# Expert result rows stored from ACT's queue instead of SP's, and a reordered joint between the layers

## The chip, the cores and the metric

The kernel runs on one core of one Trainium2 chip. The metric is device time in microseconds of one launch, as the median of several runs; one more execution was taken with the profiler, and all rows below are from it. Engines: PE (TensorE, matmuls and transposes), DVE (VectorE), ACT (ScalarE), POOL (GpSimd) and SP (SyncE, here only an issuer of DMAs). SP and ACT can each issue DMAs into a queue of their own; POOL issues the indirect ones.

## The reference

One inference step of a two-layer diffusion backbone for 128 context tokens and 512 latent tokens (640 rows of 1024), in float32. Each layer is

```
h  = RMSNorm(x) * (1 + scale1) + shift1
x += gate1 * (sum of four gated attention and convolution branches) @ w_out
h2 = RMSNorm(x) * (1 + scale2) + shift2
x += gate2 * HierMoE(h2)          # top 1 of 4 groups, then top 2 of 4 experts in it
```

and a final RMSNorm follows. An expert is `silu(h2 @ w1[:, :256]) * (h2 @ w1[:, 256:])`, times `w2`; its weights are 2 MB (`w1`, 1024 x 512) and 1 MB (`w2`, 256 x 1024). There are 16 experts, and each token's row goes through two of them with a weight for each. Outputs are the normed rows of both token groups and the context's keys and values. Only the mixture of experts (MoE) of each layer, and what lies between it and the next layer or the end, is touched by the change.

## The kernel before, in words

The program is written engine by engine (`block.sync`, `block.tensor`, `block.scalar`, `block.gpsimd`, `block.vector`); within an engine the order is the order of the text, and engines meet through counted semaphores (`x.wait_ge(sem, n)`, `.then_inc(sem, n)`). Nothing is reordered by a planner. Every float32 product is done as three float16 products (high by high, high by low, low by high), so each weight block is loaded as float32, cast to a high half by ACT and subtracted into a low half by DVE (in the expert stage) or POOL.

**The expert stage.** The 1280 pairs of token row and expert are sorted into chunks of 128 rows, one expert each; 17 chunks run in the profiled data. For chunk `c` with buffer `j = c % 2`:

- SP loads three blocks of 1 MB: `w1` in two parts (`q` 0 and 1) and `w2` (`q` 2), by `load_early` (experts known from the start) and `load_next` (L783). A load waits until the low half of the block that used its buffer before has been made (`mw_lo`, `mw_lo2`).
- POOL gathers the chunk's 128 rows from `h2_rows` by an indirect DMA (L1962).
- PE turns the rows (`turn_rows`, L1325), ACT casts them (`rows_high`, L1814) and DVE makes the low half (`rows_low`, L2790).
- PE multiplies by `w1` (`gate_up`, L445), ACT takes `silu` (L1820), DVE multiplies (L2796), PE turns the product (`turn_act`, L1348), ACT scales and casts it (`act_high`, L1826), DVE makes its low half (`act_low`, L2800).
- PE multiplies by `w2` (`down`, L445) into one pair of PSUM banks that all chunks share. ACT copies them into one of two staging buffers `ybuf[j]` (`rows_back`, L1833). This copy waits until the store of chunk `c - 2` out of the same buffer has landed (`y_out[j]`), and the next `down` waits for the copy (`my_ready`).
- SP stores `ybuf[j]` (512 KB) into rows `128 c` of `y_rows` in DRAM (`store`, L840).

Chunks 0 to 9 are unrolled, then come a loop over pairs of chunks (`Fori`) and three unrolled ones at the end. ACT's order for each chunk is `act_high`, three casts of weight blocks (`part_early` or `part_high`, L1786) around `rows_high` and `silu`, then `rows_back`. At the end of layer 0's stage SP also loads the first weight blocks of layer 1 (`ada_load`, `in_load`), ACT computes `lam_exps` (L1522) from what DVE's `params` made, and PE takes two products with layer 1's `w_ada` (`ada_unit`, L963, and `ada_turn`, L945).

**The joint.** POOL waits until all stores have landed and gathers, for each of the 5 tiles of 128 tokens, the two result rows of every token into `cga` and `cgb` (L1996). For tile 0 to 4: ACT scales the gathered rows by their weight ("scale columns", L1885 and L1886), DVE (tiles 0 and 1, `combined`, L2850) or POOL (tiles 2 to 4, L2002) adds the two, PE turns the sum (`turn_rows_back`, L1426), DVE adds it to `x` (`added`, L2859). Behind layer 0, ACT then squares the tile (`square_tile`, L1475) and PE sums the squares with eight products against ones (`sum_tile`, L918); from the sums comes the norm of layer 1. `modulation` on DVE makes layer 1's `gs` (L2148). Behind layer 1 (the closing joint) PE turns the tile back (`turn_final`, L1436), ACT squares it and takes a root (L1892, L1895), DVE writes the normed rows (`final_rows`, L2866 and L2870) and SP stores them.

Idle products (`idle(n)`, L995) are float32 products of ones by ones into a bank that nobody reads; each shows as two matmuls of 128x256. They stand ahead of the joint (10) and behind each tile's step (6, then 3 each).

Of the kernel before, what the change touches and what calls it, by code (L numbers as in the profile page):

```python
# [14 lines left out]
ds = bass.ds  # L15

P = 128
LAYERS = 2
# [64 lines left out]
def build(nc, t):  # L83
    ctx = ExitStack()
    with ctx:
# [507 lines left out]
        def _(sp):  # L593
# [54 lines left out]
            for l in range(LAYERS):  # L648
# [183 lines left out]
                        sp.wait_ge(mw_lo2.sem, past + (c - 1))  # L832
                    load(ds(e, 1), j, q)

                sp.wait_ge(*filled(0, CHUNKS * 16))

                def store(c, j, row):

                    sp.wait_ge(my_ready.sem, past + (c + 2))
                    sp.dma_start(t["y_rows"][ds(row, P), :] if not isinstance(row, int) else t["y_rows"][row:row + P, :],  # L840
                                 ybuf[j]).then_inc(y_out[j].sem, 16)

                for c in range(10):
                    if c < 8:
                        load_early(c + 5, 1)
                        if c:
                            load_early(c + 4, 2)
                    elif c == 8:
                        load_early(12, 2)
                    else:  # L850
                        load_next(13, 1, 0, 13)
                    store(c, c % 2, P * c)
                    if c < 7:
                        load_early(c + 6, 0)
                    elif c > 7:
                        load_next(c + 5, 0, c % 2, c + 5)
                with sp.Fori(5, p) as i:
                    for n in range(2):
                        load_next(i * 2 + (4 + n), 1, 1 - n, i * 2 + (4 + n))
                        load_next(i * 2 + (3 + n), 2, n, i * 2 + (3 + n))  # L860
                        store(i * 2 + n, n, i * (2 * P) + n * P)
                        load_next(i * 2 + (5 + n), 0, n, i * 2 + (5 + n))
                load_next(p * 2 + 4, 1, 1, p * 2 + 4)
                load_next(p * 2 + 3, 2, 0, p * 2 + 3)
                store(p * 2, 0, p * (2 * P))
                load_next(p * 2 + 4, 2, 1, p * 2 + 4)
                store(p * 2 + 1, 1, p * (2 * P) + P)
                if ahead:
                    for n in range(2):
                        sp.wait_ge(mw_lo.sem, past * 2 + (p * 4 + (7 + n)))  # L870
# [3 lines left out]
                    for u in range(2):  # L874
                        sp.wait_ge(mw_lo.sem, past * 2 + (p * 4 + (9 + u)))
                        in_load(l + 1, u)
                for c in range(3):
                    store(p * 2 + (c + 2), c % 2, p * (2 * P) + (c + 2) * P)
                    if c == 0:
                        sp.wait_ge(mw_lo2.sem, past + (p * 2 + 5))  # L880
                        if ahead:
                            ada_load(l + 1, 7)
                        else:
                            sp.dma_start(gfrow, t["final_norm_g"].rearrange("(o n) -> o n", o=1).partition_broadcast(P)
                                         ).then_inc(gfin_in.sem, 16)
                if ahead:
                    late_load(l + 1)

# [9 lines left out]
        def _(pe):  # L898
# [112 lines left out]
            for l in range(LAYERS):  # L1011
# [401 lines left out]
                    ada_turn(l + 1, 3)  # L1413
                else:
                    pe.wait_ge(my_ready.sem, past + (p * 2 + 6))
                idle(10)

                def turn_rows_back(tile):

# [20 lines left out]
                for step in range(TILES + 1):  # L1440
                    if step < TILES:
                        turn_rows_back(step)
                    if step >= 1:
                        if ahead:
                            sum_tile(l + 1, step - 1)
                        else:
                            turn_final(step - 1)
                    if step < TILES:
                        if step:
                            idle(3, 2 * ((step - 1) % 2))  # L1450
                        else:
                            idle(6)


        @block.scalar
        def _(act):
# [72 lines left out]
            for l in range(LAYERS):  # L1529
# [299 lines left out]
                def rows_back(c, j, ci):  # L1829

                    act.wait_ge(my_done.sem, past + (c + 2))
                    act.wait_ge(y_out[j].sem, (ran if j else b) * 16 + (ci * 16 + 16))
                    act.copy(ybuf[j], PS[:, 3, :]).then_inc(my_ready.sem, 1)  # L1833

                rows_high(0, 0, True)
                rows_high(1, 1, True)
                silu(0, 0, True)
                part_early(2, 0)
                for c in range(10):
                    act_high(c, c % 2)  # L1840
                    part_early(c + 2, 1)
                    if c:
                        part_early(c + 1, 2)
                    rows_high(c + 2, c % 2)
                    silu(c + 1, 1 - c % 2)
                    part_early(c + 3, 0)
                    rows_back(c, c % 2, c // 2)
                act.wait_ge(started.sem, 1)
                act.wait_ge(*route_ready(l, 1))
                p = pairs_now(act)  # L1850
                with act.Fori(5, p + 1) as i:
                    for n in range(2):
                        c, j = i * 2 + (1 + n), 1 - n
                        act_high(i * 2 + n, n)
                        part_high(i * 2 + (2 + n), 1, n, 1 - n, i + n)
                        part_high(c, 2, j, n, i)
                        rows_high(i * 2 + (2 + n), n)
                        silu(c, j)
                        part_high(i * 2 + (3 + n), 0, j, n, i + 1)
                        rows_back(i * 2 + n, n, i)  # L1860
                act_high(p * 2 + 2, 0)
                part_high(p * 2 + 4, 1, 0, 1, p + 1)
                part_high(p * 2 + 3, 2, 1, 0, p + 1)
                rows_high(p * 2 + 4, 0)
                silu(p * 2 + 3, 1)
                rows_back(p * 2 + 2, 0, p + 1)
                act_high(p * 2 + 3, 1)
                part_high(p * 2 + 4, 2, 0, 1, p + 1)
                silu(p * 2 + 4, 0)
                rows_back(p * 2 + 3, 1, p + 1)  # L1870
                act_high(p * 2 + 4, 0)
                if ahead:
                    lam_exps(l + 1)
                rows_back(p * 2 + 4, 0, p + 2)
                act.activation(stat[:, 2, 15:16], epsc[:, :], ACT.Sqrt)
                if ahead:
                    for u in range(2):
# [3 lines left out]
                for step in range(TILES + 4):  # L1881
                    if step < TILES:
# [1 line left out]
                        if step >= 2:  # L1884
                            act.mul(cgb[:, step, :], cgb[:, step, :], rcol[:, 6, step:step + 1])  # L1885
                        act.mul(cga[:, step, :], cga[:, step, :], rcol[:, 5, step:step + 1]).then_inc(ca_ready.sem, 1)  # L1886
                    if ahead and 0 <= step - 2 < TILES:
                        square_tile(l + 1, step - 2)
                    if not ahead and 0 <= step - 2 < TILES:
                        tile = step - 2  # L1890
                        act.wait_ge(*yf_done(0, tile + 1))
                        act.activation(sqy[:, tile % 2, :], PS[:, 2 + tile % 2, :], ACT.Square,  # L1892
                                       accum_out=stat[:, 2, tile:tile + 1]).then_inc(sq_ready.sem, 1)
# [115 lines left out]
        def _(dve):  # L2009
# [179 lines left out]
            for l in range(LAYERS):  # L2189
# [684 lines left out]
                if l + 1 < LAYERS:  # L2874
# [2 lines left out]
                        band_add(l + 1, g)  # L2877
                    lam_last(l + 1)
                dve.drain()
                for step in range(TILES + 2):  # L2880
                    if step < 2:
                        combined(step)
                    if 0 <= step - 1 < TILES:
                        added(step - 1)
                    if l + 1 < LAYERS and step == 4:
                        modulation(l + 1, 0)
                    if l + 1 == LAYERS and 0 <= step - 2 < TILES:
                        final_rows(step - 2)

# [60 lines left out]
```

## Time and profile before

| | us |
|---|---|
| median of 3 runs (lowest, highest) | 1789.45 (1785.05, 1790.92) |
| profiled execution, device time | 1784.39 |
| its span, first to last instruction | 1782.5 |
| PE busy | 1628.8 (91%) |
| DVE busy | 1171.2 (66%) |
| ACT busy | 891.7 (50%) |
| chain that ended last, share of PE | 67% |
| chain, share of DMA `y_rows<-scratch` (the stores) | 3% |
| chain, share of DMA `arena<-in_moe_w` (expert weights) | 2% |

A busy share is over the whole span, and the stages differ. The chain is followed back from the last instruction, at each step to what released it. In the rows below, times are from the span's start; layer 0's expert stage ends near 885 us and layer 1's near 1745 us. PEclk is TensorE's granted clock, 1.00 for 2.4 GHz and 0.50 for 1.2 GHz. A row of SPq or ACTq is the issue of a DMA, not its transfer; a row of DMA in the chain is the time from issue to landing.

### The profile page before, as it was taken

What the parts mean: (1) busy time and instruction counts of PE and PEld (TensorE: products, weight loads), DVE (VectorE), ACT (ScalarE), POOL (GpSimd) and SP (SyncE); (2) the same over time, 40 slices, a digit from 0 to 9 for tenths busy, and PEclk for the clock granted to TensorE, in tenths of its full rate; (3) what the DMA queues carried; (4) which work ended last, traced back from release to release, by engine and by line L of the source; (5) the groups of instructions that cost most, each with busy time, mean ns of one, the idle gap of its engine ahead of it and who ended that gap; (6) DMA issues with size and microseconds to landing.
All of it is one profiled execution on the core that took longest, in us unless ns stands there. A gap on an engine that the chain in (4) does not pass through costs nothing.

```text
span 1782.5 us, 33888 instructions
## 1 busy us (share of the span) xinstructions
PE 1628.8 (91%) x13289; PEld 1103.4 (62%) x13289; DVE 1171.2 (66%) x1877; ACT 891.7 (50%) x1477; POOL 474.4 (27%) x434
## 2 busy tenths in 40 slices
PE   5899989999999996999889999899999899879995
PEld 3478766777765565544466887667766655645444
DVE  4495354777734847898656926477774375589974
ACT  3322555666642122787643226466665411348874
POOL 0223243112222212224043314321222412212214
PEclk8999999999999998999989999999999999999998
DMA  9565445532135566899945552232223376379985
GB/s 321 191 213 181 151 133 198 199 122 78 58 126 193 187 213 234 295 405 407 339 174 170 187 180 90 81 105 78 74 75 105 104 257 229 128 282 404 405 315 201
DMA packets 191627, 351.49 MB, mean 197 GB/s; under 512 B 15795, under 2 KB 99314, under 8 KB 191218
## 3 DMA queue, kind: packets, MB, share of 16 engines
q1 hardware_dynamic: 182005, 320.17, 50.9%
q0 software_dynamic: 7776, 28.32, 4.3%
q8 instruction: 105, 1.72, 0.4%
q10 hardware_dynamic: 1693, 0.89, 0.2%
q14 instruction: 48, 0.39, 0.1%
HBM read 288.32 MB, written 61.01 MB: 196 GB/s over the span
## 4 chain that ended last, share of the span: by engine, by line
PE 67%; DVE 12%; DMA 7%; ACT 6%; issue 5%; DVEq 2%; SPq 1%; POOL 1%; ACTq 0%; POOLq 0%
PE PS L445 40%; PE PS L452 12%; PE PS L1193 3%; PE PS L1177 3%; DMA y_rows<-scratch 3%; PE PS L963 2%; DMA arena<-in_moe_w 2%; DVE arena L2591 2%; PE PS L928 1%; PE PS L945 1%; ACT arena L1617 1%; SPq L783 1%; DVE arena L2790 1%; PE PS L1325 1%; DMA hpart<-y_rows,wulo 1%
## 5 line engine op out<-in xcount | busy, mean ns | idle before, releaser
L1909 POOL TENSOR_TENSOR wlo<-wf,whi 128x256 f16<-128x256 f32 (+1 forms) x276 | 294.3, 1101 | 848.9 <-ACT whi L1533 797.5
L445 PE MATMUL PS<-hpart,whi 128*128 128x320 f16 x2048 | 423.1, 300 | 19.0 <-ACT arena L1617 17.8
L445 PE MATMUL PS<-hpart,wlo 128*128 128x320 f16 x1024 | 306.4, 299 | 0.0
L445 PEld LDWEIGHTS PS<-hpart,whi 128*128 128x128 f16 x2048 | 190.0, 98 | 108.6 <-issue 39.7
L445 PE MATMUL PS<-whi,hpart 128*128 128x256 f16 (+1 forms) x1280 | 203.2, 268 | 3.6 <-DVE scratch L2215 3.6
L445 PE MATMUL PS<-wlo,hpart 128*128 128x256 f16 (+1 forms) x640 | 169.3, 268 | 0.0
L445 PE MATMUL PS<-arena 128*128 128x64 f16 (+1 forms) x1944 | 163.0, 235 | 2.6 <-DVE arena L2790 2.6
L2397 DVE TENSOR_REDUCE stat<-PS 128x1 f32<-128x640 f32 (+1 forms) x160 | 110.6, 712 | 80.2 <-PE PS L1177 77.6
L1617 ACT ACTIVATE arena<-PS,pcol 128x320 f32<-128x320 f32 x128 | 67.5, 527 | 167.3 <-PE PS L445 162.2
L452 PE MATMUL PS<-hpart,whi 128*128 128x128 f16 (+1 forms) x768 | 139.0, 304 | 12.4 <-DVE hpart L2072 10.8
L2225 DVE SCALAR_TENSOR_TENSOR scratch<-scratch,cw 128x655 f32<-128x655 f32 x120 | 138.8, 1198 | 4.8 <-issue 0.4
L445 PEld LDWEIGHTS PS<-whi,hpart 128*128 128x128 f16 x1280 | 122.9, 98 | 28.6 <-issue 16.1
L445 PEld LDWEIGHTS PS<-arena 128*128 128x128 f16 x1944 | 102.7, 98 | 49.5 <-issue 4.8
L1707 ACT ACTIVATE scratch<-PS,stat 128x640 f32<-128x640 f32 (+1 forms) x160 | 113.0, 709 | 39.2 <-DVE stat L2397 38.5
L1533 ACT CAST whi<-wf 128x1024 f16<-128x1024 f32 (+1 forms) x84 | 109.8, 1307 | 33.3 <-PE PS L452 16.0
L445 PEld LDWEIGHTS PS<-hpart,wlo 128*128 128x128 f16 x1024 | 100.2, 98 | 39.2
L2382 DVE TENSOR_TENSOR arena<-PS,arena 128x640 f16<-128x640 f32 (+1 forms) x120 | 85.5, 713 | 49.4 <-ACT arena L1726 46.3
L452 PEld LDWEIGHTS PS<-hpart,whi 128*128 128x128 f16 x768 | 67.6, 99 | 61.0 <-issue 13.1
L1726 ACT CAST arena<-PS 128x640 f16<-128x640 f32 (+1 forms) x120 | 72.8, 607 | 57.0 <-PE PS L1193 56.9
L1580 ACT COPY arena<-PS 128x256 f32<-128x256 f32 (+1 forms) x80 | 28.8, 360 | 143.4 <-PE PS L445 143.4
L2591 DVE TENSOR_TENSOR arena<-arena 128x2048 f16<-128x2048 f32 x40 | 95.4, 2385 | 7.3 <-ACT arena L1786 6.9
L445 PE MATMUL PS<-arena,scratch 128*128 128x512 f16 x408 | 93.6, 379 | 2.9 <-DVE scratch L2800 2.9
(374 smaller groups left out, 2944.5 us busy)
## 6 DMA issues: line engine op xcount, KB each, us to landing
arena<-in_moe_w SPq DMA_DIRECT2D x56, 1024.0 KB, 13.4
arena<-in_w_ada SPq DMA_DIRECT2D x48, 1024.0 KB, 7.9
wf<-in_w_gate SPq DMA_DIRECT2D x32, 1024.0 KB, 6.1
wf<-in_moe_w SPq DMA_DIRECT2D x28, 1024.0 KB, 13.6
g_rows<-arena SPq DMA_DIRECT2D x128, 160.0 KB, 1.8
wf<-in_w_in SPq DMA_DIRECT2D x18, 1024.0 KB, 9.5
y_rows<-scratch SPq DMA_DIRECT2D x34, 512.0 KB
arena<-g_rows SPq DMA_DIRECT2D x24, 640.0 KB, 4.8
```

The lines of the kernel that those rows point to most:

```text
L445: ins = pe.matmul(out, st, mv, start=first and n == 0, stop=last and n == 2)
L452: ins = pe.matmul(pr(pair)[:, a:b], st, mv[:, a:b], start=first and n == 0, stop=last and n == 2)
L1177: ins = pe.matmul(pr(m % 2)[:, a:b], (qThi, qThi, qTlo)[n][q], (kThi, kTlo, kThi)[n][k], start=n == 0, stop=n == 2)
L1533: return act.copy(whi[j][:, a:b] if dst is None else dst, wf[j][:, a:b])
L1617: act.activation(sg(n), bank(7, 320), ACT.Tanh, scale=0.5, bias=pcol[:, PC_BG + u % 4 * 8 + d:PC_BG + u % 4 * 8 + d + 1]).then_inc(g_ready ...
L1707: act.activation(ex[:, m % 4, 0:nk], pr(m % 2)[:, 0:nk], ACT.Exp, bias=stat[:, 0, m:m + 1], accum_out=stat[:, 1, m:m + 1]).then_inc(ex_rea ...
L1726: act.copy(pthi[:, hd % 2, 0:nk], pr(2)[:, 0:nk]).then_inc(pt_hi.sem, 1)
L1909: ins = pool.tensor_tensor(lo[:, a:b], wf[j][:, a:b], hi[:, a:b], ALU.subtract)
L2225: ins = dve.scalar_tensor_tensor(out=zacc[:, c, :], in0=zpad[:, c, k:k + NZ], scalar=cw[:, c, k:k + 1], in1=zacc[:, c, :], op0=ALU.mult, o ...
L2382: dve.tensor_tensor(ptlo[:, hd % 2, 0:nk], pr(2)[:, 0:nk], pthi[:, hd % 2, 0:nk], ALU.subtract).then_inc(pt_ready.sem, 1)
L2397: dve.tensor_reduce(stat[:, 0, m:m + 1], pr(m % 2)[:, 0:nk], AX_X, ALU.max, negate=True).then_inc(mx_ready.sem, 1)
L2591: dve.tensor_tensor(mwlo[3 * j + q], mwf[3 * slot + q], mwhi[3 * j + q], ALU.subtract).then_inc((mw_lo2 if q == 2 else mw_lo).sem, 1)
```

## The change

Five edits, in the order of the text:

1. SP's function `store` and its calls go, with the wait for `filled` (that `y_rows` was written once with finite numbers). ACT gets the same `store`, called right behind each `rows_back`; it waits for its own copy (`my_ready`) and issues the DMA. The `filled` wait now stands ahead of ACT's first `rows_high`.
2. PE's ten idle products ahead of the joint stay only behind the last layer.
3. In both joints, of the idle products behind each tile's step (6 behind the first, 3 behind each of the others) 2 behind the first remain.
4. ACT's squares come one step later: in step `s` it scales tile `s`, then squares tile `s - 3` instead of `s - 2`.
5. DVE's `modulation` for layer 1 moves from the middle of the joint (between the additions of tiles 2 and 3 on one side and of tile 4 on the other) to ahead of it.

```diff
@@ block.sync @@
-                sp.wait_ge(*filled(0, CHUNKS * 16))
-
-                def store(c, j, row):
-
-                    sp.wait_ge(my_ready.sem, past + (c + 2))
-                    sp.dma_start(t["y_rows"][ds(row, P), :] if not isinstance(row, int) else t["y_rows"][row:row + P, :],
-                                 ybuf[j]).then_inc(y_out[j].sem, 16)
...
-                    store(c, c % 2, P * c)
...
-                for c in range(3):
-                    store(p * 2 + (c + 2), c % 2, p * (2 * P) + (c + 2) * P)
-                    if c == 0:
-                        sp.wait_ge(mw_lo2.sem, past + (p * 2 + 5))
-                        if ahead:
-                            ada_load(l + 1, 7)
...
+                sp.wait_ge(mw_lo2.sem, past + (p * 2 + 5))
+                if ahead:
+                    ada_load(l + 1, 7)
...
@@ block.tensor @@
-                idle(10)
+                if not ahead:
+                    idle(10)
...
-                    if step < TILES:
-                        if step:
-                            idle(3, 2 * ((step - 1) % 2))
-                        else:
-                            idle(6)
+                    if step == 0:
+                        idle(2)
@@ block.scalar @@
+                def store(c, j, row):
+
+                    act.wait_ge(my_ready.sem, past + (c + 2))
+                    act.dma_start(t["y_rows"][ds(row, P), :] if not isinstance(row, int) else t["y_rows"][row:row + P, :],
+                                  ybuf[j]).then_inc(y_out[j].sem, 16)
+
+                act.wait_ge(*filled(0, CHUNKS * 16))
                 rows_high(0, 0, True)
...
                     rows_back(c, c % 2, c // 2)
+                    store(c, c % 2, P * c)
...
                 rows_back(p * 2 + 4, 0, p + 2)
+                store(p * 2 + 4, 0, p * (2 * P) + 4 * P)
...
-                    if ahead and 0 <= step - 2 < TILES:
-                        square_tile(l + 1, step - 2)
-                    if not ahead and 0 <= step - 2 < TILES:
-                        tile = step - 2
+                    if ahead and 0 <= step - 3 < TILES:
+                        square_tile(l + 1, step - 3)
+                    if not ahead and 0 <= step - 3 < TILES:
+                        tile = step - 3
...
@@ block.vector @@
                 dve.drain()
+                if l + 1 < LAYERS:
+                    modulation(l + 1, 0)
                 for step in range(TILES + 2):
...
-                    if l + 1 < LAYERS and step == 4:
-                        modulation(l + 1, 0)
```

## Rows read from the trace of the kernel before

**Rows 1.** Stretch, layer 0 experts: us, busy (count) by engine, PEclk, DMA share, GB/s

```profile
830.00:850.00 20.00, 19.26 (x100) 9.98 (x99) 18.55 (x14) 17.81 (x15) 6.83 (x4) 1.00 1.04 407
```

**Rows 2.** Waits of ACT, layer 0 expert stage: us in total, times, longest

```profile
ACT scratch L1833 <- DMA y_rows<-scratch: 13.0, 6, 2.6
```

**Rows 3.** Timeline of ACT, result copies: start, us, instruction [idle before <-releaser]

```profile
777.18 1.01 ACT L1833 COPY scratch<-PS 128x1024 f32<-128x1024 f32 x1 [1.93 <-DMA y_rows<-scratch]
787.49 1.01 ACT L1833 COPY scratch<-PS 128x1024 f32<-128x1024 f32 x1 [2.44 <-DMA y_rows<-scratch]
...
1597.99 1.01 ACT L1833 COPY scratch<-PS 128x1024 f32<-128x1024 f32 x1 [0.50 <-PE PS L445]
1598.90 0.39 ACT L1826 ACTIVATE scratch<-PS 128x256 f16<-128x256 f32 x1
1616.12 1.01 ACT L1833 COPY scratch<-PS 128x1024 f32<-128x1024 f32 x1 [0.49 <-PE PS L445]
```

**Rows 4.** Timeline of DVE, then of PE, layer 1 expert stage

```profile
1601.11 2.29 DVE L2591 TENSOR_TENSOR wlo<-wf,whi 128x2048 f16<-128x2048 f32 x1 [0.96 <-ACT whi L1786]
...
1607.20 0.39 PE L445 MATMUL PS<-whi,arena 128*128 128x512 f16 x1 [0.24 <-DVE arena L2790]
```

**Rows 5.** Timeline of ACT's DMA issues, then SP's, at the kernel's start

```profile
8.03 0.46 ACTq L572 DMA_DIRECT2D arena<-in_c_wuq  x1
8.52 1.42 ACTq L572 DMA_DIRECT2D arena<-in_c_wukv  x1
...
7.44 5.98 SPq L611 DMA_DIRECT2D arena<-in_w_ada  x1
```

**Rows 6.** Chain of waits, layer 0, its last weight load: start, us, what

```profile
844.96 15.39 DMA arena<-in_moe_w
```

**Rows 7.** Timeline of SP, layer 0: the first store issued behind that load

```profile
849.49 1.21 SPq L840 DMA_DIRECT2D y_rows<-scratch  x1
```

**Rows 8.** DMA issues, layer 0 expert stage: count, median us to landing

```profile
arena<-h_rows,wulo POOLq DMA_INDIRECT x17, 8.0
```

**Rows 9.** Timeline of ACT, layer 1: a cast that waited for its load

```profile
1717.11 1.90 ACT L1786 CAST arena<-wf 128x2048 f16<-128x2048 f32 x1 [1.62 <-DMA wf<-in_moe_w]
```

**Rows 10.** Timeline of ACT, layer 0: the stage's end

```profile
879.27 0.20 ACT L1522 ACTIVATE lamt<-lamt 128x2 f32<-128x2 f32 x1 [2.14 <-DVE lamt L2120]
880.43 1.01 ACT L1833 COPY scratch<-PS 128x1024 f32<-128x1024 f32 x1 [0.96 <-DMA y_rows<-scratch]
```

**Rows 11.** Chain of waits, the last store of layer 0, then of layer 1

```profile
881.63 3.69 DMA y_rows<-scratch
...
1742.39 2.58 DMA y_rows<-scratch
```

**Rows 12.** Timeline of PE in the layers' joint: turns, idle products, last sum

```profile
905.89 1.91 PE L1426 MATMUL PS<-ident,scratch 128*128 128x128 f32 x8
909.66 1.54 PE L995 MATMUL PS<-ones 128*128 128x256 f32 x6
911.04 1.04 PE L1426 MATMUL PS<-ident,scratch 128*128 128x128 f32 x8
...
919.83 1.95 PE L918 MATMUL PS<-ones,arena 128*128 128x1 f32 x16 [0.71 <-ACT arena L1475]
```

**Rows 13.** Timeline of ACT, then of DVE, in the layers' joint

```profile
901.14 1.04 ACT L1475 ACTIVATE arena<-xT 128x1024 f32<-128x1024 f32 x1
...
903.17 1.13 ACT L1886 ACTIVATE arena<-arena,wuhi 128x1024 f32<-128x1024 f32 x1
...
914.69 1.93 DVE L2148 SCALAR_TENSOR_TENSOR gs<-ada,pcol 128x16 f32<-128x16 f32 x1
```

**Rows 14.** Stretch of the layers' joint, columns as in group 1

```profile
906.00:908.00 2.00, 2.00 (x12) 2.00 (x10) 0.16 (x1) 1.34 (x2) 0.80 (x2) 0.50 0.00 0
```

**Rows 15.** Timeline of DVE in the closing joint

```profile
1763.91 1.28 DVE L2870 SCALAR_TENSOR_TENSOR arena<-PS,stat,arena 128x1024 f32<-128x1024 f32 x1
1765.11 2.15 DVE L2859 SCALAR_TENSOR_TENSOR xT<-PS,ada,xT 128x128 f32<-128x128 f32 x8
```

More of the change, by code:

```diff
@@ L860, in _ @@
                         load_next(i * 2 + (3 + n), 2, n, i * 2 + (3 + n))
-                        store(i * 2 + n, n, i * (2 * P) + n * P)
                         load_next(i * 2 + (5 + n), 0, n, i * 2 + (5 + n))
@@ L864, in _ @@
                 load_next(p * 2 + 3, 2, 0, p * 2 + 3)
-                store(p * 2, 0, p * (2 * P))
                 load_next(p * 2 + 4, 2, 1, p * 2 + 4)
-                store(p * 2 + 1, 1, p * (2 * P) + P)
                 if ahead:
@@ L876, in _ @@
                         in_load(l + 1, u)
-                for c in range(3):
-                    store(p * 2 + (c + 2), c % 2, p * (2 * P) + (c + 2) * P)
-                    if c == 0:
-                        sp.wait_ge(mw_lo2.sem, past + (p * 2 + 5))
-                        if ahead:
-                            ada_load(l + 1, 7)
-                        else:
-                            sp.dma_start(gfrow, t["final_norm_g"].rearrange("(o n) -> o n", o=1).partition_broadcast(P)
-                                         ).then_inc(gfin_in.sem, 16)
+                sp.wait_ge(mw_lo2.sem, past + (p * 2 + 5))
+                if ahead:
+                    ada_load(l + 1, 7)
+                else:
+                    sp.dma_start(gfrow, t["final_norm_g"].rearrange("(o n) -> o n", o=1).partition_broadcast(P)
+                                 ).then_inc(gfin_in.sem, 16)
                 if ahead:
@@ L1447, in _ @@
                             turn_final(step - 1)
-                    if step < TILES:
-                        if step:
-                            idle(3, 2 * ((step - 1) % 2))
-                        else:
-                            idle(6)
+                    if step == 0:
+                        idle(2)
         @block.scalar
@@ L1860, in _ @@
                         rows_back(i * 2 + n, n, i)
+                        store(i * 2 + n, n, i * (2 * P) + n * P)
                 act_high(p * 2 + 2, 0)
@@ L1866, in _ @@
                 rows_back(p * 2 + 2, 0, p + 1)
+                store(p * 2 + 2, 0, p * (2 * P) + 2 * P)
                 act_high(p * 2 + 3, 1)
@@ L1870, in _ @@
                 rows_back(p * 2 + 3, 1, p + 1)
+                store(p * 2 + 3, 1, p * (2 * P) + 3 * P)
                 act_high(p * 2 + 4, 0)
```

## The prediction

> **What bounds the kernel now.** I read the page first: PE is busy 91% of the span and the chain that ended last is two thirds PE. The change touches none of the long matmul phases, only the two expert stages (one per layer) and the two joints behind them, so everything below is read there. I took the views in this order: the stretches (who is full), the waits of ACT, the timelines of ACT, DVE, PE and SP, and the chain.
>
> In the expert stage of layer 0 the DMA engines are full: share 1.04 and 407 GB/s, with PE at 19.26 of 20 us and DVE at 18.55 [rows 1]. So three things stand close together: bytes, PE, and the loop that feeds PE. ACT loses 13.0 us there in six waits for a result store to land, before it may overwrite the staging buffer (`rows_back`, L1833) [rows 2]. In layer 0's middle two copies are 787.49 - 777.18 = 10.31 us apart, each with such a wait; in layer 1, without them, two chunks take 1616.12 - 1597.99 = 18.13 us, 9.07 each [rows 3].
>
> The loop behind the 9.07 runs through ACT: copy of chunk c, `act_high`, casts, then DVE's subtraction, which waited 0.96 us for ACT, then PE's next gate product, which waited 0.24 us for DVE [rows 4]. It closes over two chunks. ACT has gaps, but not at this place: `act_high` starts 0.91 us after the copy's start, 0.10 before the copy has ended [rows 3].
>
> **The change, part by part.**
>
> *ACT's price for a store.* The store now stands between copy and `act_high`. It waits for the copy's end (the overlap of 0.10 goes), is handed over (0.03, the gap between two issues) and issued: 0.46 to 1.42 us for a load issued by ACT [rows 5]. I take 0.46: 18 of the 19 issues in that stretch are like this row (0.25 to 0.53), also those made while SP's own issue was held for 5.98 us [rows 5]. So 0.6 us per store, with 1.57 as the upper end; below 0.46 nothing speaks for. Queued behind it on ACT are `act_high`, two casts, `rows_high` and `silu`, on which DVE and then PE wait.
>
> *Body of layer 1.* Six loops of two chunks (chunks 0 to 12) times 0.6 is 3.6 us. Near the end the casts wait for loads, one for 1.62 us [rows 9]: that much lateness costs nothing. Left: 2.0 us (0 if the loads give more room; 6 x 1.57 - 1.6 = 7.8 at the upper price).
>
> *What the stores do to the loads.* SP's queue is served in order: the last weight load of the chain takes 15.39 us from issue to landing [rows 6], and the store issued after it, at 849.49 [rows 7], stands behind it. From ACT's queue that store and half the next get in ahead of the load. A store is 512 KB, 1.29 us at 407 GB/s: 1.5 of them make the load 1.9 us late (0 if order stays as it is; 2.6 for two). I take 1.9 because the gathers, which have a queue of their own, land in 8.0 us in the same full stretch [rows 8]. In layer 1 this lies beside the 2.0 us of the loop, not on top of it.
> The Trainium skill, page "DMA: Bandwidth & Descriptors", section "Queues, rings and completion order", says that each DMA engine takes turns between the queues that have work. The 8.0 against 15.39 us agrees. By that rule the 1.9 stands; if all queues formed one line it would be 0.
>
> *SP without the stores.* 17 waits and issues per layer go from SP, ahead of `load_early` and `load_next`. With DMA at 1.04 of its time, an earlier issue only makes the line longer. I take 0; cover gone, it would be worth what the first rival says.
>
> *End of layer 0's stage.* ACT's last copy waited 0.96 us for a store [rows 10]. That goes, but next on ACT is late: `act_high` of the last chunk comes 0.6 later, so DVE's parameters for layer 1 and `lam_exps` behind them move from 879.27 to 879.87, and the copy starts at 880.07 instead of 880.43: -0.36. The last store took 3.69 us behind layer 1's loads and takes 2.58 on an empty queue [rows 11]: -1.11. With the load's +1.9: +0.4 for layer 0 (-1.5 to +3.5).
>
> *End of layer 1's stage.* No store wait to lose; `act_high` of the last chunk is 0.6 later and nothing covers it. Layer 1 together: +2.6 (0.6 to 9.4).
>
> *Joint of the layers.* Before, the last sum of squares ends at 919.83 + 1.95 = 921.78 [rows 12]. The idle products behind each sum (1.54 us a group, four of them) go, and so does the `gs` step of 1.93 us between DVE's last two additions [rows 13], which moves under DVE's idle time before the first gather. The square of tile 0, at 901.14, now comes behind tile 3's two products, which ended at 904.30 [rows 13]; with it out of their way they can end up to 1.04 sooner, as far as tile 3's gather lets them: I put 903.6. Then the square (1.04) ends at 904.65, its sum (1.95) at 906.6. From there PE alternates three turns and two sums: 3 x 1.91 + 2 x 1.95 = 9.6, to 916.2; the last addition (2.15, [rows 15]), square and sum add 5.1: 921.4, a gain of 0.4. That is with turns at 1.2 GHz. At 2.4 GHz a turn takes 1.04 [rows 12] and the same steps end at 918.9, -2.8. I take the slow value: between 906 and 908 the granted clock was 0.50 although idle products stood on both sides of tile 0's sum [rows 14], so without them I expect no better. Other end: products not sooner at all, +0.6. The ten idle products ahead of the joint stand in PE's waiting time; their cost is nothing, and losing them slows the first turn to 1.91, which ends before DVE, busy combining tile 1, needs it.
>
> *Closing joint.* DVE is back to back there: final rows 1.28, addition 2.15, with no gap at 1765.11 [rows 15]. Eight idle products fewer (1.54/6 each) would give 2.05 at most; the square one tile later holds the final rows of tile 0 back by at most one product of 1.13. PE is not the limit, so I take +0.2.
>
> **The sum.** +0.4 - 0.4 + 2.6 + 0.2 = +2.8 us on the profiled execution's 1784.39 (span 1782.5, 1.9 around it): 1787.2. The median of the runs shown, 1789.45, lies 5.06 above it, so 1792. About 0.3% (5.4 us) is what a measurement can tell from no change; the forecast is within it.
>
> **Rivals.**
>
> *Faster: the store waits were worth their price.* If layer 0's 10.31 us per chunk comes from the waits and not from the bytes, five chunks return to 9.07: -6.2, and no load is made late: -6.2 - 0.36 - 1.11 = -7.7 for layer 0, sum -5.3, 1784; with the joint at full clock 1782. For it: 13.0 us of waits, and stores in the chain. Against: 407 GB/s at a share of 1.04 while they wait.
> The Trainium skill, same page, section "Issuing engines are not separate DMA queues", says that DMAs of all issuers run on the same engines, and more issuers save only issue time. The full share agrees. By that rule this gain is 0 and 1792 stays.
>
> *Slower: ACT's issue is dear.* At 1.42 us the price is 1.57: layer 1 +9.4, layer 0 +1.9 + 0.6 - 0.15 = +2.35, sum +11.5, 1801. It decides once 7 x price - 1.6 passes 5.2, that is from about 1.0 us per store. For it: the one dear issue of the 19, made beside a full SP queue. Against: the other 18.
>
> *Joint at full clock.* -2.8 for -0.4: 1790. For it: after 909.66 turns take 1.04. Against: [rows 14].
>
> *The stores land no sooner.* Then layer 0 keeps its wait and the loads their order: 0 - 0.4 + 2.6 + 0.2 = +2.4, 1792 again.
>
> **Chances.** Forecast 0.38 (own range 1788 to 1797), dear issue 0.20, waits worth their price 0.24, joint at full clock 0.13, no sooner 0.05. Slower: 0.06 of the forecast and 0.19 of the dear issue, 0.25. Faster: 0.15 of the second rival's 0.24 and 0.01 of the joint's, 0.16. Same: 0.59. The range, 1782 to 1800, reaches the fast end of the one rival and most of the other.
>
> **What would show it.** ACT's store issues near 0.46 us and `act_high` some 1.5 us after the copy's start: the price. No wait of L1833 for a store, and stores landing in 3 to 4 us: the queue. Two chunks in layer 1 taking 18.7 us: the loop. DMA still full while layer 0's chunks come no faster on average: the bytes. Clock 0.5 through the joint and its last sum some 0.4 us earlier against the gather's start. Wrong would be: layer 0's stage shorter by more than 3 us, or two chunks of layer 1 still at 18.1.

## The result, and the profile after

The changed kernel took 1800.56 us in the median of four runs (1799.22 to 1803.57), the kernel before 1788.34 in the runs beside it: a ratio of 1.0069 (95% interval 1.0050 to 1.0087), 12.2 us slower. The prediction was 1792 with a range of 1782 to 1800; the time lies just outside it. The profiled execution of after spans 1797.4 us, 14.9 more than before.

The span can be cut at five events that each kernel has: the first gate product of an expert stage (PE), POOL's step in front of the joint's gathers, the end of the last sum of squares, and the same two in layer 1. In the timelines they stand at 715.43, 885.54, 921.78, 1583.48 and 1745.18 us before, and at 714.88, 889.64, 931.36, 1591.87 and 1759.02 after.

| part | before | after | change | predicted |
|---|---|---|---|---|
| up to the first expert stage | 715.43 | 714.88 | -0.55 | 0 |
| expert stage of layer 0, up to the gathers | 170.11 | 174.76 | +4.65 | +0.4 |
| joint of the layers, up to the last sum | 36.24 | 41.72 | +5.48 | -0.4 |
| layer 1 up to its experts | 661.70 | 660.51 | -1.19 | 0 |
| expert stage of layer 1, up to the gathers | 161.70 | 167.15 | +5.45 | +2.6 |
| closing joint | 37.32 | 38.38 | +1.06 | +0.2 |

The timeline of ACT in the changed kernel (start, us, instruction, idle time before it and its releaser) answers to [rows 3] and [rows 9]. L1818 is the copy of a result, L1823 the issue of its store, L1811 `act_high`, L1771 a weight cast.

```profile
827.49 1.90 ACT L1771 CAST whi<-arena 128x2048 f16<-128x2048 f32 x1 [3.57 <-DMA arena<-in_moe_w]
...
884.78 1.01 ACT L1818 COPY scratch<-PS 128x1024 f32<-128x1024 f32 x1 [1.51 <-PE PS L445]
...
1607.38 1.01 ACT L1818 COPY scratch<-PS 128x1024 f32<-128x1024 f32 x1 [0.51 <-PE PS L445]
1608.42 0.35 ACTq L1823 DMA_DIRECT2D y_rows<-scratch  x1
1608.87 0.38 ACT L1811 ACTIVATE scratch<-PS 128x256 f16<-128x256 f32 x1 [0.48 <-ACT scratch L1818]
...
1626.09 1.01 ACT L1818 COPY scratch<-PS 128x1024 f32<-128x1024 f32 x1 [0.49 <-PE PS L445]
```

`act_high` now starts 1.49 us after the copy's start, where it was 0.91 [rows 3]: a price of 0.58 per store, of which the issue is 0.35. Two chunks of layer 1 take 1626.09 - 1607.38 = 18.71 us; they took 18.13 [rows 3]. No copy of the expert stages waits for a store any more, but a cast of layer 0 waits 3.57 us for a weight load.

The timeline of PE, changed kernel: L445 is the `down` product of the last chunk of layer 0, L905 the sum of squares of one tile (the last row holds two).

```profile
880.15 4.45 PE L445 MATMUL PS<-arena,scratch 128*128 128x512 f16 x12 [1.90 <-DVE scratch L2797]
...
909.04 3.58 PE L905 MATMUL PS<-ones,arena 128*128 128x1 f32 x16 [3.85 <-ACT arena L1460]
...
914.22 3.41 PE L905 MATMUL PS<-ones,arena 128*128 128x1 f32 x16
...
919.23 3.41 PE L905 MATMUL PS<-ones,arena 128*128 128x1 f32 x16
...
924.24 7.12 PE L905 MATMUL PS<-ones,arena 128*128 128x1 f32 x32
```

The last sum before took 1.95 us [rows 12]. Each sum is now near twice that. The stretches of the changed kernel, with the columns of [rows 1] (the third number from the right is the granted clock), say why: 0.50, TensorE's lower level, through the whole row of sums.

```profile
904.00:908.00 4.00, 1.18 (x7) 0.95 (x5) 3.38 (x14) 3.63 (x5) 2.39 (x2) 0.90 0.87 332
912.00:916.00 4.00, 4.00 (x21) 4.00 (x21) 1.54 (x6) 0.01 (x1) 1.43 (x1) 0.50 0.01 2
928.00:932.00 4.00, 3.36 (x16) 3.27 (x16) 0.23 (x2) 0.27 (x1) 0.00 (x0) 0.50 0.00 0
```

And the sums are on the path. The chain of waits of the changed kernel (start, us, what) goes from the last store over the gathers into them:

```profile
885.96 3.47 DMA y_rows<-scratch
...
909.04 3.58 PE PS L905 x16
912.61 1.81 PE PS L1414 x8
914.42 3.21 PE PS L905 x16
917.63 1.81 PE PS L1414 x8
```

### The profile page after: what moved, and what is told of

Its sections match the earlier page's. It is cut to its first block, busy times and chain, and to the rows that moved or that the text cites. A ratio compares the mean times of both kernels' runs of the same rounds, so it can differ in the third digit from the quotient of the medians.

```text
span 1797.4 us, 33715 instructions
## 1 busy us (share of the span) xinstructions
PE 1631.8 (91%) x13205; PEld 1102.3 (61%) x13205; DVE 1169.2 (65%) x1877; ACT 892.3 (50%) x1477; POOL 471.0 (26%) x434
## 4 chain that ended last, share of the span: by engine, by line
PE 68%; DVE 12%; ACT 7%; issue 5%; DMA 4%; DVEq 2%; POOL 1%; SPq 1%; ACTq 0%; POOLq 0%
PE PS L445 41%; PE PS L452 12%; PE PS L1180 3%; PE PS L1164 3%; PE PS L950 2%; DMA arena<-in_moe_w 2%; DVE arena L2588 2%; PE PS L915 1%; PE PS L932 1%; ACT arena L1771 1%; ACT scratch L1818 1%; ACT arena L1602 1%; DVE arena L2787 1%; PE PS L905 1%; PE PS L1312 1%
## 5 line engine op out<-in xcount | busy, mean ns | idle before, releaser
L445 PE MATMUL PS<-hpart,whi 128*128 128x320 f16 x2048 | 423.4, 300 | 19.0 <-ACT arena L1602 17.8
L445 PE MATMUL PS<-hpart,wlo 128*128 128x320 f16 x1024 | 306.5, 299 | 0.0
L445 PEld LDWEIGHTS PS<-hpart,whi 128*128 128x128 f16 x2048 | 190.1, 98 | 108.6 <-issue 39.7
L445 PE MATMUL PS<-whi,hpart 128*128 128x256 f16 (+1 forms) x1280 | 203.2, 268 | 3.6 <-DVE scratch L2212 3.6
L445 PE MATMUL PS<-wlo,hpart 128*128 128x256 f16 (+1 forms) x640 | 169.3, 268 | 0.0
L445 PE MATMUL PS<-arena 128*128 128x64 f16 (+1 forms) x1944 | 164.4, 236 | 2.5 <-DVE arena L2787 2.5
L445 PEld LDWEIGHTS PS<-whi,hpart 128*128 128x128 f16 x1280 | 123.0, 98 | 28.6 <-issue 16.1
L445 PEld LDWEIGHTS PS<-arena 128*128 128x128 f16 x1944 | 103.1, 98 | 50.7 <-issue 6.6
L445 PEld LDWEIGHTS PS<-hpart,wlo 128*128 128x128 f16 x1024 | 100.3, 98 | 39.3
L445 PE MATMUL PS<-arena,scratch 128*128 128x512 f16 x408 | 95.3, 384 | 4.3 <-DVE scratch L2797 4.3
```

What stands on the lines that cost most here:

```text
L445: ins = pe.matmul(out, st, mv, start=first and n == 0, stop=last and n == 2)
```

## The experiments

Theory: the store's price in ACT's loop and the half clock in the joint make the loss. Rivals: stores that get ahead of the loads make it, and in the joint the order of the squares. The kernel after was timed as told above; the others in three groups, each beside the kernel before (medians 1788.24, 1787.31, 1786.86). Parts as in the table above, from one profile each:

| kernel | ratio (95% interval) | stage 0 | joint | stage 1 | closing |
|---|---|---|---|---|---|
| before | 1 | 170.11 | 36.24 | 161.70 | 37.32 |
| after | 1.0069 (1.0050 to 1.0087) | 174.76 | 41.72 | 167.15 | 38.38 |
| joints_alone | 1.0018 (1.0003 to 1.0032) | 169.54 | 41.71 | 161.60 | 38.55 |
| store_alone | 1.0067 (1.0045 to 1.0088) | 173.51 | 43.66 | 169.33 | 38.57 |
| idle_back | 1.0063 (1.0041 to 1.0085) | 175.03 | 41.48 | 167.66 | 37.37 |
| store_late | 1.0043 (1.0027 to 1.0058) | 171.48 | 44.02 | 163.30 | 38.29 |
| before_again | one run | 169.84 | 38.25 | 162.00 | 38.19 |
| mod_early | 0.9994 (0.9983 to 1.0006) | 169.12 | 37.90 | 162.50 | 38.60 |
| warm_joint | 0.9987 (0.9976 to 0.9999) | 170.94 | 35.36 | 162.76 | 38.56 |
| idle_few | 0.9995 (0.9985 to 1.0004) | 169.85 | 39.99 | 162.41 | 36.71 |
| square_late | 1.0037 (1.0023 to 1.0051) | 170.05 | 45.78 | 162.30 | 37.77 |
| after_square_back | 1.0053 (1.0037 to 1.0068) | 174.28 | 37.76 | 167.22 | 38.76 |
| warm_start | 0.9998 (0.9987 to 1.0009) | 170.19 | 35.94 | 162.95 | 38.71 |

### The two halves of the change

joints_alone: only the edits of idle products, squares and modulation, stores on SP as before.

```diff
+                if not ahead:
                     idle(10)
...
+                    if step == 0:
+                        idle(2)
...
+                    if ahead and 0 <= step - 3 < TILES:
+                        square_tile(l + 1, step - 3)
...
+                if l + 1 < LAYERS:
+                    modulation(l + 1, 0)
```

> The kernel before with the edits of the two joints alone (idle products, square one tile later, modulation ahead); the stores stay on SP. From the trace of the changed kernel: joint of the layers +5.5 us, closing joint +1.0. Theory 'half clock': the sums of squares take 3.4 to 3.6 us instead of 1.95 here too, about +6.5, 1795 us. Rival 'the joint was slow only because the stores had shifted the work ahead of it': sums at 1.95, +0.5, 1789.

1790.86 us. Its joint is that of the changed kernel to 0.01 us, so it is slow without any moved store. The first sum, in its timeline of PE:

```profile
906.22 3.57 PE L918 MATMUL PS<-ones,arena 128*128 128x1 f32 x16 [4.66 <-ACT arena L1473]
```

But the time is only 2.6 us above before, not 6.5. The parts of one profile do not add up to medians: the first profile of before was one of its faster executions, see before_again.

store_alone: only the stores moved.

```diff
-                    store(c, c % 2, P * c)
...
                     rows_back(c, c % 2, c // 2)
+                    store(c, c % 2, P * c)
```

> The kernel before with the stores on ACT's queue alone; both joints as before. Theory: the expert stages carry their part by themselves: layer 0 +4.1 us up to the gathers, layer 1 +5.5, together +8 to +9.6, 1797 us, and the sums take 1.95 again. Rival 'the loss of layer 0 needs the missing idle products or the moved work': under +6, 1794 or less.

1799.71 us, 11.5 above before and more than was expected: the stores alone cost about as much as the whole change. Both stages carry their part. The sums, expected at full clock again, were not (timeline of PE):

```profile
879.29 2.76 PE L445 MATMUL PS<-arena,scratch 128*128 128x512 f16 x12 [1.91 <-DVE scratch L2799]
...
906.20 3.58 PE L905 MATMUL PS<-ones,arena 128*128 128x1 f32 x16 [3.90 <-ACT arena L1462]
...
914.04 3.41 PE L905 MATMUL PS<-ones,arena 128*128 128x1 f32 x16
...
921.72 1.91 PE L905 MATMUL PS<-ones,arena 128*128 128x1 f32 x16
```

All idle products are there, yet the first two sums run at the lower level, behind a wait of 3.90 us. So the clock can drop here with no idle product missing. The joint takes 43.66 us, 5.4 to 7.4 more than in the two profiles of before, without one of the joint's edits. (Part of the wait is new: in this kernel, idle_back and store_late DVE's first additions start 1.75 to 1.99 us late, behind the second turn. What holds them is not shown. In after and after_square_back they start at once, so this does not explain the joint of the changed kernel.)

### Where the store stands

store_late: the store of a chunk is issued ahead of the next `silu` instead of behind its copy; joints as before.

```diff
                         rows_high(i * 2 + (2 + n), n)
+                        store(i * 2 + (n - 1), 1 - n, i * (2 * P) + (n - 1) * P)
                         silu(c, j)
                         part_high(i * 2 + (3 + n), 0, j, n, i + 1)
                         rows_back(i * 2 + n, n, i)
-                        store(i * 2 + n, n, i * (2 * P) + n * P)
```

> The stores on ACT's queue, but each issued some 4.5 us later, ahead of the next silu, where ACT waits 0.9 us for PE; joints as before. Theory 'price between copy and act_high': two chunks of layer 1 back at 18.1 us (18.7 in the changed kernel), its stage 5 us shorter, layer 0 2 to 4 us shorter; 1788 to 1790 us. Rival 'stores ahead of the loads': layer 0 stays 4 us longer than before, 1792 to 1793 us.

Timeline of ACT, layer 1 (copy L1820, `act_high` L1813, store L1825):

```profile
1606.43 1.01 ACT L1820 COPY scratch<-PS 128x1024 f32<-128x1024 f32 x1 [0.51 <-PE PS L445]
1607.34 0.39 ACT L1813 ACTIVATE scratch<-PS 128x256 f16<-128x256 f32 x1
...
1610.68 0.35 ACTq L1825 DMA_DIRECT2D y_rows<-scratch  x1
...
1624.56 1.01 ACT L1820 COPY scratch<-PS 128x1024 f32<-128x1024 f32 x1 [0.49 <-PE PS L445]
```

The same issue, made 3.2 us later while ACT still runs a weight cast, costs nothing: two chunks take 18.13 us again. Over all profiles, stage 0 takes 169.95 us (mean of 8) with the stores on SP, 174.40 (mean of 4) with the store behind the copy and 171.48 here; stage 1 162.28, 167.84 and 163.30. So of the +4.4 and +5.6 that the stores cost, 2.9 and 4.5 are the place between copy and `act_high` (store_late has one profile); 1.5 and 1.0 remain. Cut at the starts of the 17 result copies of a stage, with the same means (us):

| | layer 0, 1st to 16th | 16th to last | layer 1, 1st to 16th | 16th to last |
|---|---|---|---|---|
| stores on SP | 143.70 | 5.98 | 138.48 | 4.76 |
| behind the copy | 147.14 | 6.75 | 142.18 | 6.31 |
| store_late | 146.20 | 4.89 | 140.04 | 4.76 |

Between the first and the 16th copy of layer 0, 2.5 of the 3.4 us stay when the store moves, and there the rival holds: the stores get ahead of the loads. DMA issues between 720 and 865 us (count, KB, median us from issue to landing, of those whose landing the profile has), in before_again and then here:

```profile
arena<-in_moe_w SPq DMA_DIRECT2D x21, 1024.0 KB, 14.9
y_rows<-scratch SPq DMA_DIRECT2D x14, 512.0 KB, 13.7
```

```profile
arena<-in_moe_w SPq DMA_DIRECT2D x21, 1024.0 KB, 17.8
y_rows<-scratch ACTq DMA_DIRECT2D x14, 512.0 KB, 6.9
```

All eight profiles with the stores on SP have 14.9 to 15.6 us for these loads; after, idle_back, after_square_back and store_late have 17.5 to 18.3.

Of the place's share, 1.9 us in layer 0 and 1.5 in layer 1 lie at the last chunk. There the store delays `act_high`, and PE waits longer ahead of the last `down`: 1.90 us in layer 0 instead of 1.20, 2.41 in layer 1 instead of 1.71. In three of the four kernels with the store behind the copy the clock then fell on this product in layer 0 (4.41 to 4.45 us), in two of the four in layer 1 (4.45); with the shorter wait it took 2.76 in all nine others. In the kernel before (timeline of PE, layer 0):

```profile
876.35 2.76 PE L445 MATMUL PS<-arena,scratch 128*128 128x512 f16 x12 [1.20 <-DVE scratch L2800]
```

ACT's waits in layer 0, in store_late (us in total, times, longest):

```profile
ACT whi L1773 <- DMA arena<-in_moe_w: 7.1, 3, 4.1
ACT arena L1773 <- DMA arena<-in_moe_w: 5.2, 4, 1.9
```

With the three shorter groups of this view ACT waits 14.1 us for weight loads, against 4.2 in the kernel before, whose 13.0 us of waits for stores [rows 2] are gone. One wait has become another. The eighth copy stands 63.75 us behind the first, against 67.31 before, so 3.6 us were won; over the nine chunks behind it 4.8 are lost again. The median, 1794.15, is above what the stages explain: its joint was again a slow one, 44.02.

The Trainium skill, page "DMA: Bandwidth & Descriptors", section "Issuing engines are not separate DMA queues", says that the DMAs of all issuers run on the same DMA engines and that more issuers only save issue time. That they share the engines agrees with the exchange of 13.0 us of store waits for 9.9 of load waits. That only issue time changes does not agree: from ACT's queue the stores landed in 6.9 us instead of 13.7, and the loads in 17.8 instead of 14.9.

### The joint

idle_back: the changed kernel with all idle products back.

```diff
-                if not ahead:
-                    idle(10)
+                idle(10)
...
-                    if step == 0:
-                        idle(2)
+                    if step < TILES:
+                        if step:
+                            idle(3, 2 * ((step - 1) % 2))
+                        else:
+                            idle(6)
```

> The changed kernel with the idle products of both joints put back; the square one tile later and the modulation ahead stay. Theory 'half clock': sums back at 1.95, joint of the layers 4 to 6 us shorter, 1795 us. Rival 'order' (the joint is long because the square of tile 0 comes behind the products of tile 3): the joint stays at 41.7 us from the first gather step to the end of the last sum, 1800 us within 1.5.

1798.95 us, the rival's side. The joint is 0.24 us shorter. Timeline of PE:

```profile
909.19 3.58 PE L905 MATMUL PS<-ones,arena 128*128 128x1 f32 x16 [4.98 <-ACT arena L1462]
...
917.03 1.94 PE L905 MATMUL PS<-ones,arena 128*128 128x1 f32 x16
```

The later sums are at full clock, but the first is not, behind a wait of 4.98 us, and the idle products take their own time. The theory fell in this form: idle products put back do not shorten the joint.

before_again: the kernel before, profiled once more.

> The kernel before, unchanged, for a second profile of it. The first profile had a mean clock of 0.978 and 36.2 us from the start of the gathers to the last sum of squares; of the 19 runs of this kernel that were timed, clocks lie between 0.971 and 0.979 and spans between 1778 and 1791 us. Theory 'the joint of the kernel before is at half clock in some executions': at a clock near 0.973 two or more sums take 3.4 us or more and the joint 40 us or more. Rival 'its joint is always like the first profile': 36.2 within 0.5, and the span differs elsewhere.

Timeline of PE:

```profile
902.10 3.57 PE L918 MATMUL PS<-ones,arena 128*128 128x1 f32 x16 [2.32 <-ACT arena L1475]
...
909.30 1.84 PE L918 MATMUL PS<-ones,arena 128*128 128x1 f32 x16
```

Neither: one slow sum, not two, and 38.25 us. The first sum stood behind a wait of 2.32 us here and ran at the lower level; in the first profile it stood behind one of 2.04 and ran at full clock (1.95 us), and the clock fell behind it, to 0.50 between 905 and 908 us [rows 14]. So the joint of before goes either way, and the profile that the prediction read was one of the good ones.

mod_early, idle_few and square_late each make one of the three joint edits on the kernel before. First the modulation:

```diff
+                if l + 1 < LAYERS:
+                    modulation(l + 1, 0)
                 for step in range(TILES + 2):
...
-                    if l + 1 < LAYERS and step == 4:
-                        modulation(l + 1, 0)
```

> The kernel before with the modulation ahead of the joint alone; stores, squares and idle products as before. It takes up to 2.2 us of DVE from between the last two additions, of which PE's turn covers all but 0.5. Theory: -0.5 to -1, 1787 us, not told from no change. Rival 'DVE's step stood on the path in full': -2, 1786.

1786.67 us, no difference that can be told. Then the idle products:

```diff
-                idle(10)
+                if not ahead:
+                    idle(10)
...
+                    if step == 0:
+                        idle(2)
```

> The kernel before with fewer idle products alone (both joints), squares and modulation as before. Theory 'half clock': all sums at 3.4 to 3.6 us, joint of the layers 41 us, 1791 us, like the joints' edits together (1790.9). Rival 'the square one tile later costs, not the idle products': 1788, no change.

1786.01 us: no loss. All sums are at the lower level, as the theory has it; timeline of PE:

```profile
901.28 3.58 PE L918 MATMUL PS<-ones,arena 128*128 128x1 f32 x16 [2.10 <-ACT arena L1473]
...
920.75 3.57 PE L918 MATMUL PS<-ones,arena 128*128 128x1 f32 x16 [0.85 <-ACT arena L1473]
```

The joint is 1.7 to 3.8 us longer than in the two profiles of before, the closing joint 0.6 to 1.5 shorter. Slow sums without idle products between them cost little more than fast ones with them: the two joints together took 0.3 to 3.1 us more than in the two profiles of before, and the median shows no loss.

And the squares (the closing joint's likewise):

```diff
-                    if ahead and 0 <= step - 2 < TILES:
-                        square_tile(l + 1, step - 2)
+                    if ahead and 0 <= step - 3 < TILES:
+                        square_tile(l + 1, step - 3)
```

> The kernel before with the squares one tile later alone (both joints); idle products, modulation and stores as before. The three joint edits together came to +2.6 us, two of them alone to about -1 each. Theory 'the later square holds the chain': first sum of the layers' joint 2.4 us later against the gathers' start, closing joint 1.5 to 2 us longer; 1790 to 1791 us. Rival 'the joint edits only cost together, through the clock': 1788 within 1.

1794.57 us, a loss of 7.7 and more than was expected. Timeline of PE:

```profile
906.20 3.58 PE L918 MATMUL PS<-ones,arena 128*128 128x1 f32 x16 [4.83 <-ACT arena L1475]
909.64 2.91 PE L995 MATMUL PS<-ones 128*128 128x256 f32 x6
```

The first sum starts 906.20 - 885.78 = 20.4 us behind the gathers' start, against 16.7 before. PE stands still for 4.83 us, the clock falls, and a group of idle products, kept here, takes 2.91 instead of 1.54 [rows 12], on the path. The joint is the longest of all.

after_square_back: the changed kernel with that last diff reversed.

> The changed kernel with the squares put back by one tile; stores, fewer idle products and modulation stay. Theory: half clock stays (sums 3.4 to 3.6 us), but the joint of the layers is about 2 us shorter (39.5 to 40) and the closing joint 1.5 (37); 1797 us. Rival: no change, 1800.

1796.48 us. Timeline of PE:

```profile
904.74 2.08 PE L905 MATMUL PS<-ones,arena 128*128 128x1 f32 x16 [1.45 <-ACT arena L1460]
...
908.43 3.41 PE L905 MATMUL PS<-ones,arena 128*128 128x1 f32 x16
```

The joint is back at 37.76, 4.0 less than after, though all but the first sum are slow; the closing joint did not get shorter. So of the three joint edits the square one tile later is the one that costs in the layers' joint; square_late shows it by time as well, while the ratios of this kernel and of after, 1.0053 and 1.0069, have intervals that overlap.

warm_joint is a version meant to beat both: stores on SP, modulation ahead, and the idle products where PE waits longest.

```diff
                         if ahead:
+                            if step == 1:
+                                idle(8)
                             sum_tile(l + 1, step - 1)
...
-                            idle(6)
+                            idle(2 if ahead else 6)
```

> The kernel before with the modulation ahead, and in the layers' joint the idle products moved to where PE waits longest: two instead of six between the first two turns, eight ahead of the first sum of squares. Theory 'PE's wait ahead of the first sum drops the clock': first sum at 1.95 instead of 3.57, joint of the layers 36 us, median 2 to 4 us below before, 1785 us. Rival 'the clock falls whatever stands there': first sum at 3.4 or more, 1788 or above.

1785.17 us. The first sum comes straight behind the idle products, at full clock (timeline of PE):

```profile
901.05 3.62 PE L995 MATMUL PS<-ones 128*128 128x256 f32 x16
904.50 1.84 PE L918 MATMUL PS<-ones,arena 128*128 128x1 f32 x16
```

The joint is the shortest of all, 35.36, and the ratio's interval ends below 1, by little. It is the lowest ratio found, but not one that can be told from those of mod_early and idle_few.

warm_start adds idle products to warm_joint, around the spread in front of layer 1, and leaves only two behind the closing joint's first step (the diff shows the first of these).

```diff
                 if l:
+                    idle(3)
                     spread(l, 0)
+                    idle(7)
```

> A version meant to beat both: the kernel warm_joint (stores on SP, modulation ahead, idle products ahead of the first sum), with idle products also ahead of and behind the spread of layer 1's scales, and only two in the closing joint. Theory 'PE enters the up-product at half clock because it stood still': spread 1.3 us instead of 2.5, first products of layer 1 at 2.4 GHz, 1.5 to 2.8 us; closing joint 1 us shorter; 1782 to 1783 us. Rival 'the clock is given and taken by an account over longer time': the gain is lost again within layer 1, 1785 us.

1787.03 us, no gain over before. The spread takes 1.35 us instead of 2.50 and the first products 0.70 instead of 1.23, as meant. But the chain of waits then shows the up-product in pieces, each as DVE's next scaled columns are done:

```profile
931.82 1.80 PE PS L452 x12
...
933.66 1.80 PE PS L452 x12
...
935.50 1.80 PE PS L452 x12
```

A faster PE waits here for DVE, which makes such a step in 1.84 us. From the end of the last sum to layer 1's first projection product 36.90 us (921.78 to 958.68, before) became 35.43 (922.04 to 957.47): 1.5 us won, which the median does not show. What took it is not settled.

## Why the prediction was wrong, step by step

**The price of a store on ACT: right.** 0.58 against 0.6 in these rows; all 34 issues took 0.34 to 0.37 us. The measured time came out where the rival "ACT's issue is dear" had put it (1801), but its cause did not occur: that was luck.

**Two chunks of layer 1: right at 18.7; the sum for the stage was too small.** In after, copies 1 to 13 lie 2.76 us further apart than before, where 3.6 - 1.6 = 2.0 was predicted; the next three chunks add 0.99, taken as covered by load waits; the last adds 0.71 (0.6 predicted). Together 4.46 against 2.6. The first chunk's other 1.0 is the clock at its start, 0.50 in after and 1.00 in before: in before_again, with no store moved, it was 0.50 too, and that chunk took 1.3 us longer than in the first profile of before. The failed term is the slack of 1.6, of which at most 0.7 was there. The likely reason, which no run isolates: SP asks for a load when DVE has freed its buffer, so loads that follow the loop come later with it and are no reserve.

**Layer 0, +0.4 predicted, +4.65 in after and +4.4 by the means.** Three terms failed. The loads made late by the stores, 1.9: the mechanism was right, and the term too small, as the 2.5 us show that stay in store_late. The price in the loop was left out here, because the bytes were taken as the bound: 0.9 by the place of the store between the first and the 16th copy, although the DMA engines are full [rows 1]. And the stage's end, put at -0.36 - 1.11 = -1.47, came out at +0.7 (0.77 for the last copy, -0.06 for the landing behind it). The rest, 0.3, lies ahead of the first copy.

**The stage's end in layer 0.** The wait of 0.96 for a store [rows 10] went, and in store_alone the last two copies lie 5.59 us apart instead of 5.89: -0.30, predicted -0.36. In after they lie 7.15 apart: PE stood 1.90 us ahead of the last `down`, which then ran at the lower level, 4.45 us instead of 2.76. The forecast followed the late `act_high` to `lam_exps` and the copy, and put nothing for this product. In store_alone a wait of 1.91 left the clock up, so the wait alone does not decide it. The last store was to land in 2.58 us on an empty queue; it took 3.47, before 3.69 [rows 11].

**The rival "the store waits were worth their price".** In part: counted from the first copy, the eighth comes 1.9 us earlier in after and 3.6 in store_late. Over the nine chunks behind it they lose 6.6 and 4.8.

**The joint, -0.4 predicted, +5.48 in the profiles.** The first square came out as said: its end was predicted 904.65 - 885.54 = 19.1 us behind the gathers' start and lies at 908.99 - 889.64 = 19.35. What failed is the price of a sum: the turns were taken at 1.2 GHz (1.91), the sums beside them at 2.4 (1.95). In the chain four sums take 3.58 + 3.21 + 3.20 + 3.58 = 13.57 us instead of 7.8, +5.8: the whole miss. Behind it stands the later square: its own delay of 2.5 us was in the sum, but not that the first sum then stands behind a longer wait of PE (3.85 us, 2.04 before) and at the lower level. With the square in its old place and four of five sums slow, the joint took 37.76 (after_square_back). The missing idle products, which the forecast made the reason for the slow turns, cost nothing net in idle_few. The forecast's other end, "products not sooner at all", comes to +0.3 by its own steps (904.30 for 903.6), not +0.6.

**Modulation, SP without stores, closing joint.** mod_early cannot be told from before. No run isolates SP's issues. The closing joint is 36.71 to 38.76 over all profiles; +1.06 lies within that spread. Of its idle products 16 of 18 go, each two matmuls and so 1.54/3 us, where the forecast counted eight at 1.54/6.

**The sum.** Stages +10.0 by the means instead of +3.0; the joint +3.5 to +5.5 against the two profiles of before, instead of -0.4; -1.2 for layer 1's phases in between, where nothing was predicted. Together 12 to 14, measured 12.2. The closing joint is left out of this sum, and the parts come from single profiles, so it shows the size and not each tenth.

The Trainium skill, page "TensorE: Matmul & The Clock Gate", section "Part 1: The HAM clock gate (the "warmup" mystery)", says that the low clock is the array's resting state and activity releases it. The traces agree: every first sum that ran at the lower level stood behind a wait of PE, and in warm_joint and warm_start, with idle products ahead of the first sum, no such wait shows and the clock stayed at 1.00 through the sums.

## What to carry to other kernels

Put a DMA issue where its engine has a long instruction running or waits anyway: between two links of the loop the store cost 0.58 us, 3 us further on nothing in the two chunks of layer 1 that are shown, and the two stages were 7.4 us shorter, nearly half of that at their ends. A second queue is not free even so: ask what the moved transfers get ahead of, here 1 MB loads that landed 2 to 3 us later. When the clock may fall in a stretch, price every product in it at the lower level, the small ones too, and look first at the longest wait of PE ahead of it.

## What was not expected of the hardware

- A sum of 16 products of 128x1 in float32 takes 1.84 to 1.95 us at 2.4 GHz and 3.41 to 3.58 at 1.2.
- The kernel before varies by itself: in its first 19 timed runs spans lie between 1778 and 1791 us and mean clocks between 0.971 and 0.979, and its two profiles differ in when the clock fell in the joint, ahead of the first sum of squares or behind it.
- Idle products that run at the lower level cost 2.91 us for six matmuls instead of 1.54, so in the wrong place they lengthen the path that they were to shorten.
- With 1 MB loads waiting in SP's queue, a store of 512 KB landed in 13.6 to 14.6 us (medians of six profiles) from that queue, and in 6.9 to 7.5 us (four profiles) from ACT's.
